# Expert and gMLP weights stored in DRAM as pieces of 128 rows by 2048 or 1024 numbers

### What does this kernel compute?

```python
for i in range(DEPTH):                                   # DEPTH = 2, D = 1024, x (2, 8192, 1024) f32
    sh_m, sc_m, gt_m, sh_f, sc_f, gt_f = jnp.split((c_act @ ada_w[i] + ada_b[i])[:, None, :], 6, axis=-1)
    h = x * (1 + sc_m) + sh_m
    y = sliding_window_sink_attention(h, ...) if i % 2 == 0 else chunked_spatial_gating(h, ...)
    x = layer_norm(DEEPNORM_ALPHA * x + (1 + gt_m) * y, ...)
    h = x * (1 + sc_f) + sh_f
    y = hierarchical_moe(h, ...)     # 32 experts, top group, top 2 in it; per expert w_gate_up 1024x512, w_down 256x1024
    x = layer_norm(DEEPNORM_ALPHA * x + (1 + gt_f) * y, ...)

# chunked_spatial_gating (gMLP): w_in 1024x4096, w_out 2048x1024
z = jax.nn.gelu(h @ w_in + b_in, approximate=False)
u, v = jnp.split(z, 2, axis=-1)
v = layer_norm(v, sgu_ln_g, sgu_ln_b)
mixed = jnp.einsum('gts,bnsgc->bntgc', ws, v) + b_s.T[None, None, :, :, None]
return (u * mixed) @ w_out + b_out
```

### What does the change do?

The host stores each expert as three pieces of 128 rows by 2048 f32 numbers, and each gMLP block as four pieces of 128 rows by 1024; the last is 4096 bytes a row. Every copy and load of them then has an access pattern with an axis for the piece, on the source and on the destination. Bytes, number of transfers, order and waits stay as they were, and so does what lies in SBUF. The copied experts (`wb`) keep rows of 6144 bf16 numbers.

```diff
-    winP_d = din("gmlp_w_inP", [8, 128, 4096])
+    winP_d = din("gmlp_w_inP", [8, 4, 128, 1024])
-    woutP_d = din("gmlp_w_outP", [4, 128, 4096])
+    woutP_d = din("gmlp_w_outP", [4, 4, 128, 1024])
-    wmoe_d = din("moe_w", [2, NE, 128, 6144])
+    wmoe_d = din("moe_w", [2, NE, 3, 128, 2048])
...
+        def pieces(v, n):
+            return v.rearrange("p (c n) -> p c n", c=n)
+
+        def rows_of(d):
+            return d.rearrange("c p n -> p c n")
...
-                pool.dma_start(out=wb_d[l, ex], in_=wmoe_d[l, ex]).then_inc(*cast_w.next(l, ex))
+                pool.dma_start(out=pieces(wb_d[l, ex], 3), in_=rows_of(wmoe_d[l, ex])).then_inc(*cast_w.next(l, ex))
...
-                    pool.dma_start(out=v, in_=wmoe_d[l, ex]).then_inc(*ld_w[s].next(l, ex))
+                    pool.dma_start(out=pieces(v, 3), in_=rows_of(wmoe_d[l, ex])).then_inc(*ld_w[s].next(l, ex))
...
-                pool.dma_start(out=win[c].rearrange("p k n -> p (k n)"), in_=winP_d[c]).then_inc(*turn)
+                pool.dma_start(out=xw[:, c * 4096:(c + 1) * 4096].rearrange("p (c n) -> p c n", c=4), in_=rows_of(winP_d[c])).then_inc(*turn)
...
-                        pool.dma_start(out=wo2[c].rearrange("p j n -> p (j n)"), in_=woutP_d[c]).then_inc(*turn)
+                        pool.dma_start(out=wo2[c], in_=rows_of(woutP_d[c])).then_inc(*turn)
...
     shared["moe_w"] = np.ascontiguousarray(np.concatenate(
-        [wgu.reshape(2, 32, 128, 4096), wdn.reshape(2, 32, 128, 2048)], axis=-1))
+        [wgu.reshape(2, 32, 128, 4096), wdn.reshape(2, 32, 128, 2048)], axis=-1)
+        .reshape(2, 32, 128, 3, 2048).transpose(0, 1, 3, 2, 4))
```

More of the change, by code:

```diff
@@ L529, in load @@
             def load(ex):
-                pool.dma_start(out=W[:, (ex % 4) * 6144:(ex % 4 + 1) * 6144], in_=wmoe_d[l, ex]).then_inc(*dn_w[l].next(ex))
+                pool.dma_start(out=pieces(W[:, (ex % 4) * 6144:(ex % 4 + 1) * 6144], 3), in_=rows_of(wmoe_d[l, ex])).then_inc(*dn_w[l].next(ex))
             def fold(ex):
@@ L555, in dense_pool @@
                     pool.wait_ge(*dn_w[l].at("main", ex - 4))
-                pool.dma_start(out=v, in_=wmoe_d[l, ex]).then_inc(*dn_w[l].next("main", ex))
+                pool.dma_start(out=pieces(v, 3), in_=rows_of(wmoe_d[l, ex])).then_inc(*dn_w[l].next("main", ex))
             yield
@@ L2270, in _host_inputs @@
     win = np.asarray(inputs["gmlp_w_in"][0], f32).reshape(8, 128, 8, 512)
-    shared["gmlp_w_inP"] = np.ascontiguousarray(np.roll(win.transpose(2, 1, 0, 3), 4, axis=0)).reshape(8, 128, 4096)
+    shared["gmlp_w_inP"] = np.ascontiguousarray(np.roll(win.transpose(2, 1, 0, 3), 4, axis=0)
+                                                   .reshape(8, 128, 4, 1024).transpose(0, 2, 1, 3))
     bin_ = np.asarray(inputs["gmlp_b_in"], f32).reshape(2, 2048)
@@ L2278, in _host_inputs @@
     wout = np.asarray(inputs["gmlp_w_out"][0], f32).reshape(4, 4, 128, D)
-    shared["gmlp_w_outP"] = np.ascontiguousarray(wout.transpose(0, 2, 1, 3)).reshape(4, 128, 4096)
+    shared["gmlp_w_outP"] = np.ascontiguousarray(wout)
     shared["gmlp_b_out"] = np.ascontiguousarray(inputs["gmlp_b_out"], f32).reshape(1, D)
```

### What did one profiled run look like?

One profiled execution on the slowest core, in us unless ns is written; L12 is line 12 of the kernel. 1 busy time (PEld: TensorE's weight loads), 2 busy tenths in 40 slices (PEclk: granted clock), 3 DMA queues, 4 the chain that ended last, 5 costly groups with the idle time before them and its releaser, 6 DMA issues.

```text
span 2104.2 us, 31267 instructions; the slowest of 8 cores (2049.5 to 2104.2 us)
## 1 busy us (share of the span) xinstructions
PE 1304.6 (62%) x9655; PEld 801.4 (38%) x9655; DVE 1221.4 (58%) x2519; ACT 645.5 (31%) x1255; POOL 541.2 (26%) x642
## 2 busy tenths in 40 slices
PE   1578767686117766556058988877976076777700
PEld 1244444454105544344024443433433055555500
DVE  3345665665516665464157757657664555767578
ACT  1335444443102221111023443424432032222233
POOL 2131002020314444333001111201202154444344
PEclk9878888898658888778569999989988588889955
DMA  9979987879967999989954888766767639889885
GB/s 149 184 140 143 99 120 101 111 100 92 127 75 194 248 243 260 203 207 232 195 137 70 171 158 138 122 135 150 128 129 112 206 109 284 265 252 253 255 306 197
DMA packets 92555, 357.76 MB, mean 170 GB/s; under 512 B 33700, under 2 KB 33700, under 8 KB 80693
## 3 DMA queue, kind: packets, MB, share of 16 engines
q0 software_dynamic: 50800, 194.72, 57.1%
q1 hardware_dynamic: 41578, 160.85, 25.2%
HBM read 449.25 MB, written 160.58 MB: 290 GB/s over the span
## 4 chain that ended last, share of the span: by engine, by line
DMA 27%; PE 26%; DVE 25%; issue 14%; ACT 4%; another core or an unknown queue 2%; POOL 1%; SPq 1%; DVEq 1%; POOLq 0%; ACTq 0%
PE bank L878 7%; DMA sb_W<-moe_w 7%; DMA sb_W<-ys 6%; PE bank L892 3%; DMA sb_A<-adaP 3%; DMA xh<-sb_xnb 2%; PE bank L730 2%; DMA ys<-sb_hT,sb_slots 2%; DMA xd<-sb_hT 2%; PE bank L634 2%; DVE sb_hT L1618 2%; DVE sb_hT L1598 2%; PE bank L981 2%; DVE sb_x L1386 2%
## 5 line engine op out<-in xcount | busy, mean ns | idle before, releaser
L878 PE MATMUL bank<-sb_hT,sb_W 128*128 128x256 bf16 x1984 | 294.2, 312 | 54.3 <-DMA sb_W<-moe_w 54.3
L878 PEld LDWEIGHTS bank<-sb_hT,sb_W 128*128 128x128 bf16 x1984 | 215.2, 111 | 102.9 <-issue 56.4
L1165 ACT ACTIVATE sb_hT<-bank,sb_H 128x256 bf16<-128x256 f32 x256 | 130.4, 562 | 348.7 <-PE bank L860 347.8
L1598 DVE TENSOR_SCALAR sb_hT<-bank,sb_H 128x256 bf16<-128x256 f32 x256 | 127.3, 539 | 136.7 <-PE bank L860 122.3
L1800 POOL TENSOR_TENSOR sb_rstdt<-sb_mvt,sb_eps_t 128x1 f32<-128x1 f32 x48 | 8.9, 185 | 583.4 <-DVE sb_mvt L1376 583.3
L981 PE MATMUL bank<-sb_W,sb_Z 128*128 128x512 bf16 x512 | 141.3, 426 | 13.1 <-ACT sb_Z L1202 13.1
L1095 ACT ACTIVATE sb_xnb<-sb_hT,sb_nmr,sb_rstdt 128x1024 bf16<-128x1024 f32 x32 | 39.7, 1240 | 336.5 <-DVE sb_nmr L1380 302.4
L860 PE MATMUL bank<-sb_ident,sb_hT 128*128 128x128 bf16 x512 | 49.0, 240 | 144.8 <-DMA sb_hT<-xh,sb_slots 83.6
L933 PE MATMUL bank<-sb_x,sb_Z 128*128 128x512 bf16 x512 | 131.1, 402 | 6.3 <-DVE sb_cact_rep L1701 3.4
L892 PE MATMUL bank<-sb_W,sb_R 128*128 128x512 bf16 x496 | 130.3, 407 | 0.7 <-DVE sb_hT L1618 0.3
L1930 POOL DMA_INDIRECT ys<-sb_hT,sb_slots x88 | 97.4, 1107 | 106.9 <-DVE sb_hT L1618 92.3
(11 more groups left out here) (271 smaller groups left out, 2787.7 us busy)
## 6 DMA issues: line engine op xcount, KB each, us to landing
wb<-moe_w POOLq DMA_DIRECT2D x38, 1536.0 KB, 18.8
sb_W<-wb SPq DMA_DIRECT2D x36, 1536.0 KB
sb_W<-moe_w POOLq DMA_DIRECT2D x26, 1536.0 KB, 55.6
sb_W<-ys SPq DMA_DIRECT2D x64, 512.0 KB, 8.3
sb_A<-adaP POOLq DMA_DIRECT2D x30, 512.0 KB, 9.6
sb_x<-xin SPq DMA_DIRECT2D x16, 512.0 KB, 10.1
xd<-sb_x SPq DMA_DIRECT2D x16, 512.0 KB
sb_x<-gmlp_w_inP POOLq DMA_DIRECT2D x8, 1024.0 KB, 24.8
```

The lines of the kernel that those rows point to most:

```text
L878: ins = pe.matmul(banks[b][:, f * 256:(f + 1) * 256], wgu[:, k, fc:fc + 128], hTe[i][:, k, :], start=(k == 0), stop=(k == 7))
L1165: ins = act.activation(out=hTe[e % 2][:, k, :], in_=banks[0][:, k2 * 256:(k2 + 1) * 256], func=AF.Identity, scale=H1[haff][:, k:k + 1], bi ...
L1598: ins = dve.tensor_scalar(out=hTe[e % 2][:, k, :], in0=banks[1][:, k2 * 256:(k2 + 1) * 256], scalar1=H1[haff_i][:, k:k + 1], scalar2=H0[ha ...
```

### How fast was the old version?

| Profiled execution, slowest core | |
|---|---|
| median of the timed runs | 2065.41 us |
| span of this execution (the eight cores: 2049.5 to 2104.2) | 2104.2 us |
| TensorE matmul busy | 1304.6 us, 62% |
| VectorE busy | 1221.4 us, 58% |
| GpSimd's DMA queue (software_dynamic) | 50800 packets, 194.72 MB, 57.1% of 16 engines' span |
| SyncE's DMA queue (hardware_dynamic) | 41578 packets, 160.85 MB, 25.2% |
| packets of 8 KB or more | 11862 of 92555 |
| TensorE busy in 1100-1200, 1200-1300, 1300-1400, 1400-1500, 1500-1600 us (gMLP) | 89.27, 85.16, 73.30, 84.86, 84.61 us |
| DMA engines' busy share in 700-800, 800-900, 900-1000 us (experts, layer 0) | 1.01, 0.98, 0.93 |
| chain that ended last | DMA 27%, TensorE 26%, VectorE 25%, issue 14% |

### Did it help?

New time over old: 0.9887, so faster.

The changed kernel takes 2045.36 us (median of 6 runs, 2037.54 to 2056.83) against 2069.53 us of the kernel before on the same chip (6 runs): a ratio of 0.9887, with a 95% interval of 0.9854 to 0.9921. It is 1.1% faster, some 24 us. The forecast was 2010 us, a gain of 2.7%.

A forecast was written before the change was run, and what follows sets the result against it. The prediction took SyncE's small transfers to wait for turns behind GpSimd's large packets on 16 shared DMA engines. Its terms, 15 + 25 + 20 - 5 = 55 us, took 2065 to 2010 us, likely between 1955 and 2055.

The forecast's parts named there:

- 15 us in mid gMLP, from the DRAM-to-DRAM copies: Mid gMLP: only one 100 us window's TensorE dip from 85 to 73 us is open to gain, 15 us.
- 25 us at gMLP's end: gMLP's end: two stores take 52 us, TensorE mostly idle in the second (7.17 of 24 us busy); gain 25 us.
- 20 us at the end of attention: End of attention: SyncE stands 44.26 us behind a store sharing engines with four expert loads; gain 20 us.
- Minus 5 us in the expert stages: Expert stages: converting loads lose turns to 12 KB packets of copied experts, gathers queued behind them; loss 5 us.
- The rival that the forecast named: Two expert stages: smaller packets cost full engines 5%, 35 us, leaving 2045 us; chances 0.32 within 2%, 0.07 slower.

The follow-up runs named there:

- the second execution of before: The kernel before, unchanged, profiled a second time: span 2103.7 us, on a chip where its median was 2109.71 us (19 runs).

### Why was the prediction wrong?

The kernel became faster, as forecast, but by 1.1% (2045.36 us) instead of 2.7% (2010 us): less than half. The idea behind the forecast, that a queue's small transfers take turns with the other queue's packets and get through sooner when those are small, was right. The step that failed is where it was counted: the forecast put 60 us on three places where the path gained nothing (mid gMLP, gMLP's end, the end of attention), and nothing on the start of gMLP, where some 27 us were gained. **The main cause of the gain is the 12 loads of gMLP weights.** With their rows cut alone from 16384 to 4096 bytes read, the kernel measured 0.9874 of before (0.9752 to 0.9996), and the whole change beside it, on the same chip, 0.9853 (0.9760 to 0.9947). At the start of gMLP these loads share the DMA engines with the loads of expert results that VectorE combines for the first tiles. The fourth combine came 81.3 and 82.5 us after the last expert matmul in two executions of before, 55.9 us after it with the gMLP loads alone, and 54.1 to 55.3 us in three executions of the whole change: some 27 us, 1.3% of the run. Half of that shows ahead of gMLP's first matmul (68 to 55 us), the rest in the tiles after it. With the copies alone or the expert loads alone in pieces the fourth combine stayed at 82.6 and 79.6 us.

The engines' turns can be read from the combines of one core: the first two, which wait for result loads of 512 KB side by side in the queue, came 8.1 us apart before and 3.1 us in the changed kernel. Each load is 128 packets of 4 KB on 16 engines, 8 to an engine, so a turn took 1.0 us and then 0.4 us. The packets' own lengths add up to the same: 0.76 us for one of a gMLP load and 0.21 us for a 4 KB packet of the other queue before, 0.21 and 0.19 us with the rows of the gMLP loads alone cut. The Trainium skill, page "DMA: Bandwidth & Descriptors", section "Queues, rings and completion order", says that each DMA engine goes round its queues and drains a whole packet from one before it switches. The trace agrees: the turn shrank from 1.0 to 0.4 us as the other queue's packet went from 0.76 to 0.21 us.

The steps of the forecast, one by one:

- **15 us in mid gMLP, from the DRAM-to-DRAM copies: wrong.** The forecast read a 100 us window in which TensorE dipped from 85 to 73 us as a wait behind the copies' large packets. With the copies alone in pieces the kernel measured 0.9988 of before (0.9945 to 1.0031), and the stretch of gMLP up to its last input matmul 512.1 us, after 513.9. The packets were as large as the forecast said (32 KB written each, 48 to a copy). But mid gMLP was not held by what waited behind them, and what made the dip in that window stays open. The smaller packets also cost something: 16 to 21% more engine time for each byte that GpSimd's queue wrote in mid gMLP (2.42% of the engines for each MB, where it was 2.00 and 2.08%, means of eight cores).
- **25 us at gMLP's end: wrong.** The forecast put two long stores down to turns with the other queue and took their time off the path. From the last input matmul to layer 1's first expert it took 110.8 us in the second execution of before, and 111.5 and 111.9 us in two of the whole change. The turns were real for the first of the two stores. With the copies alone in pieces it landed in 8.0 to 14.4 us, where it had taken 18.0 to 30.5 us, and gMLP's last matmuls came 11 us sooner. The store is 128 packets of 2 KB, 8 to an engine, and a copy's packet lasted 3.7 us on average (one core, 1200 to 1500 us of the kernel before): eight such turns are an estimated 30 us. The second store stands in its own queue behind two 1.5 MB loads of copied experts and two smaller loads. It landed no sooner (on one core it was issued at 1611 us and landed at 1638 before, and 1593 and 1636 with the copies alone), so the gap from gMLP's last matmul to layer 1's first expert grew by what the last matmuls had gained, and more (82.9 us, where it was 64.5). In the changed kernel with those two loads issued behind the stores, ScalarE's wait for the second store went from 19.7 to 35.0 us on all cores to none on five and at most 18.9 us on three, and that gap went from 76.8 and 76.3 to 69.8 us.
- **20 us at the end of attention: wrong.** From the last matmul of the QKV projection to the first expert it took 141.8 and 142.3 us before, and 136.5 and 142.9 us in two executions of the whole change; alone, neither copies (145.2) nor expert loads (144.4) shortened it. The stores there did come through sooner (the slowest landing of an `xh` store was 86 and 87 us before, and 50 and 52 us with the whole change), but the path did not follow. What still holds it was not separated.
- **Minus 5 us in the expert stages: about right, at the edge of what can be seen.** With the expert loads alone in pieces the kernel measured 1.0045 of before (0.9995 to 1.0095), and the stretch from layer 0's first expert to gMLP was 7 us longer (425.5 us, where it was 418.1). Layer 1's was unchanged in the whole change, 295 us.
- **Missing from the sum: the start of gMLP, 27 us.** The page of the kernel before has VectorE idle for 80.6 us ahead of these combines (all 32 of them, on the slowest core) until a result load landed. The forecast gave none of it a term, nor one to the gMLP loads at all.

The rival that the forecast named, smaller packets that cost the full engines 35 us in the expert stages, did not happen at that size either; that it gave the measured time (2045 us) was luck.

### What carries over to other kernels?

Before a wait is put down to another queue's large packets, look at what stands ahead of the transfer in its own queue, and at the next transfer behind it. Smaller packets brought one store through in half its time, and the next one, behind 3 MB of its own queue, then held the path for about as long as the two had together. Cut packets where a short transfer on the critical path really shares the engines with a bulk load, and only there: in the 12 loads at one stage's start it was worth 27 us, while in 64 copies and loads elsewhere it measured no gain and cost engine time. When a change has three parts, price each by the stage in which it runs, and look for the stage where an engine is idle and waits for a landing, since a chain that names a transfer while TensorE is 23.4 of 25 us busy shows no gain.

### What did the runs show of the hardware?

- The copy of a block that is contiguous on both sides went in 48 packets, 64 KB read and 32 KB written each, and not in the 128 rows of the program. Cut to 384 packets of 8 KB read and 4 KB written, it took 16 to 21% more engine time per byte by the packets' records. A store's landing beside such copies went from 26.8 to 13.0 us on one core.
- A converting load of 128 rows of 16 KB read (8 KB written) made a turn of another queue's 4 KB packets 1.0 us long; with 4 KB read it was 0.4 us. The other queue's rate rose from 65 to 143 GB/s, and the converting loads' fell from 139 to 93 GB/s written.
- GpSimd's own time to issue a gMLP load rose with the rows in four pieces, as two rows of core 4's timeline show, the first of the kernel before and the second of the gMLP loads alone; the difference over 12 such loads is under 3 us.

```profile
993.13 0.59 POOL L1960 DMA_DIRECT2D sb_x<-gmlp_w_inP  x1
```

```profile
983.07 0.81 POOL L1963 DMA_DIRECT2D sb_x<-gmlp_w_inP  x1
```
